# Turning 25 activation tiles by VectorE block transposes and a trip through DRAM in an encoder layer

### What is the reference?

```python
def swiglu_ffn(x, w_in, w_out):                       # w_in 2048 x 11264, w_out 5632 x 2048
    g, u = jnp.split(x @ w_in, 2, axis=-1)
    return (jax.nn.silu(g) * u) @ w_out
...
    m = jax.nn.sigmoid(ga + bga) * ya + jax.nn.sigmoid(gb + bgb) * yb
    return m @ w_out
...
        f1 = swiglu_ffn(rms_norm(h, ffn1_pre_g[l]), ffn1_w_in[l], ffn1_w_out[l])
        h = h + MACARON_W * rms_norm(f1, ffn1_post_g[l])
        mix = hybrid_mixer(rms_norm(h, mix_pre_g[l]), w_in[l], b_gate[l], sink_a[l], rpb_b[l],
                           w_up_a[l], w_up_b[l], w_out[l])
        h = h + rms_norm(mix, mix_post_g[l])
        f2 = swiglu_ffn(rms_norm(h, ffn2_pre_g[l]), ffn2_w_in[l], ffn2_w_out[l])
        h = h + MACARON_W * rms_norm(f2, ffn2_post_g[l])
```

### What does the change do?

Eleven tiles of each feed-forward block and three of the four mixed tiles are no longer turned by TensorE. VectorE transposes the 32x32 blocks of the tile from `tmp` into a staging tile Z; the queue of SyncE stores Z to DRAM scratch (512 KB, 2 KB rows) and fetches it back into Y in four DMAs with 512-byte runs, which puts the blocks in their places. ScalarE and VectorE split MH and ML from Y (SBUF) and not from `tp` (PSUM), about one block of chunks later than before. Store and fetch stand in the same queue as the weight loads, between them. The last mixed tile is turned as before.

```diff
@@ sync
+            def store_blocks(z, units, di):
+                sp.wait_ge(blocks_turned, TT * units + TT * di)
+                sp.dma_start(zscr[:].rearrange("(t p f) -> p t f", t=TT, p=P), z[:, :, :]).then_inc(blocks_stored, 16)
+
+            def fetch_blocks(y, units, di):
+                sp.wait_ge(blocks_stored, 16 * units + 16 * di)
+                for j in range(4):
+                    src = bass.AP(zscr, j * P, [[NB, 32], [32 * NB, TT * 4], [1, P]])
+                    sp.dma_start(y[32 * j:32 * j + 32, :, :].rearrange("p t (i f) -> p (t i) f", i=4), src).then_inc(blocks_landed, 16)
+
+            def load(chunk, weights, chunks, col, more=0, units=None, di=0, at=0, z=Z, y=Y):
                 for k in range(0, chunks, 2):
+                    if units is not None and k == at:
+                        store_blocks(z, units, di)
+                    if units is not None and k == at + 4:
+                        fetch_blocks(y, units, di)
                     piece = (chunk + k) // 2
...
+                with sp.Fori(1, last) as i:
+                    load(c_in + DC, wi, DC, i * NB + DFF, i * (2 * DC), z0, i)
                     load(c_in + 2 * DC, wi, DC, i * NB + NB, i * (2 * DC))
-                load(c_out - DC, wi, DC, 2 * DFF - NB)
+                load(c_out - DC, wi, DC, 2 * DFF - NB, 0, z0 + last)
                 for b in range(OUT_BLOCKS):
-                    load(c_out + b * FC, wo, FC, b * NB)
+                    if b == 0:
+                        load(c_out, wo, FC, 0, 0, z0 + last + 1, 0, 16)
+                    else:
+                        load(c_out + b * FC, wo, FC, b * NB)
@@ scalar
+            def fetched_hi(y, z, dst, first, di=0):
+                act.wait_ge(blocks_landed, 64 * (z + 1) + 64 * di)
+                for t in range(TT):
+                    act.activation(dst[:, bass.ds(first, 4), t * P:(t + 1) * P].rearrange("p a (i s) -> p a i s", i=4),
+                                   y[:, t, :].rearrange("p (i a s) -> p a i s", i=4, a=4), ACT.Copy).then_inc(mt_hi, 1)
...
                     for c in range(DC):
                         split_hi(c_in + DC + c, i * (2 * DC))
+                        if c == 5:
+                            fetched_hi(Y, z0 - 1, MH, i * 4 - 4, i)
                         if c == 8:
-                            silu_gate(b_in, m0, norm, i)
+                            silu_gate(b_in, norm, z0, i)
                     for c in range(DC):
                         split_hi(c_in + 2 * DC + c, i * (2 * DC))
-                        if c == 14:
-                            turned_hi(m0, MH, i * 4, i)
@@ vector
             def gate_times_up(b, norm, di=0):
...
+                dve.wait_ge(acc_freed[b % 2], freed_before(b) + TT + 2 * di)
+                turn_blocks(Z)
+
+            def turn_blocks(z):
+                for t in range(TT):
+                    dve.transpose(z[:, t, :].rearrange("p (j a s) -> p a j s", j=4, a=4),
+                                  tmp[:, t, :].rearrange("p (a j s) -> p a j s", a=4, j=4)).then_inc(blocks_turned, 1)
+
+            def fetched_lo(y, j, hi, lo, first, di=0):
+                for t in range(TT):
+                    dve.wait_ge(mt_hi, TT * j + t + 1 + TT * di)
+                    dve.tensor_tensor(lo[:, bass.ds(first, 4), t * P:(t + 1) * P].rearrange("p a (i s) -> p a i s", i=4),
+                                      y[:, t, :].rearrange("p (i a s) -> p a i s", i=4, a=4),
+                                      hi[:, bass.ds(first, 4), t * P:(t + 1) * P].bitcast(F32).rearrange("p a (i s) -> p a i s", i=4),
+                                      ALU.subtract).then_inc(mt_lo, 1)
@@ tensor, in the loop of ffn
                     for c in range(DC):
-                        if c == 5:
-
-                            pe.wait_ge(acc_freed[(b - 1) % 2], freed_before(b - 1) + TT + 2 * i)
-                            turn_m(m0, i)
                         chunk(c_in + 2 * DC + c, b, XH[:, c, :], XL[:, c, :], c == 0, c == DC - 1, i * (2 * DC))
@@ tensor, ahead of w_out of ffn, and in the up-projection of the mixer
-                        if j == 0 and c == 5:
-                            pe.wait_ge(acc_freed[(b - 1) % 2], freed_before(b - 1) + TT)
-                            turn_m(m0 + last)
...
-                        if u and side == 0 and c == 5:
-                            pe.wait_ge(m_ready, TT * u)
-                            turn_m(M_MIX + u - 1)
```

More of the change, by code:

```diff
@@ L91 @@
 M_F2 = M_MIX + OUT_BLOCKS
+Z_F1 = 0
+Z_MIX = FFN_IN_BLOCKS // 2
+Z_F2 = Z_MIX + OUT_BLOCKS - 1
 QK_HEADS = [(0, 4), (4, 4), (8, 2), (10, 4), (14, 4), (18, 4), (22, 4)]
@@ L197, in layer_kernel @@
         gainsT, _ = place("gainsT", [P, 3 * DC], F32, o_tmp)
+        Z, _ = place("Z", [P, TT, NB], F32, o_yl + 4096)
+        Y, _ = place("Y", [P, TT, NB], F32, o_yl + 8192)
+        Zmix, _ = place("Zmix", [P, TT, NB], F32, o_m)
+        Ymix, _ = place("Ymix", [P, TT, NB], F32, o_m + 4096)
+        zscr = nc.dram_tensor("turned_blocks", [TT * P * NB], F32)
         rscr = nc.dram_tensor("rpb_padded", [B_H * RPB_USED * GRID_W * PADW], F32)
@@ L241, in layer_kernel @@
         m_ready, mt_turned, mt_hi, mt_lo = map(sem, ["m_ready", "mt_turned", "mt_hi", "mt_lo"])
+        blocks_turned, blocks_stored, blocks_landed = map(sem, ["blocks_turned", "blocks_stored", "blocks_landed"])
         qt_turned, qt_act, qt_dve = map(sem, ["qt_turned", "qt_act", "qt_dve"])
@@ L262, in _ @@
         def _(sp):
-            def load(chunk, weights, chunks, col, more=0):
+            def store_blocks(z, units, di):
[7 more added lines that the diff above has]
+            def load(chunk, weights, chunks, col, more=0, units=None, di=0, at=0, z=Z, y=Y):
                 for k in range(0, chunks, 2):
+                    if units is not None and k == at:
+                        store_blocks(z, units, di)
+                    if units is not None and k == at + 4:
+                        fetch_blocks(y, units, di)
                     piece = (chunk + k) // 2
@@ L271, in load, with ffn @@
                     sp.dma_start(raw[:, piece % RAW, :, :], src).then_inc(raw_landed[piece % RAW], 16)
[L273 to L277, removed]
-                    load(c_in, wi, DC, 0)
-                with sp.Fori(1 if begun else 0, DFF // NB - 1) as i:
-                    load(c_in + DC, wi, DC, i * NB + DFF, i * (2 * DC))
+            def ffn(c_in, c_out, wi, wo, z0, begun=0):
+                if not begun:
+                    load(c_in, wi, DC, 0)
+                    begun = DC
+                last = DFF // NB - 1
+                load(c_in + begun, wi[(begun - DC) * P:, :], 2 * DC - begun, DFF)
+                load(c_in + 2 * DC, wi, DC, NB)
+                with sp.Fori(1, last) as i:
+                    load(c_in + DC, wi, DC, i * NB + DFF, i * (2 * DC), z0, i)
                     load(c_in + 2 * DC, wi, DC, i * NB + NB, i * (2 * DC))
-                load(c_out - DC, wi, DC, 2 * DFF - NB)
+                load(c_out - DC, wi, DC, 2 * DFF - NB, 0, z0 + last)
                 for b in range(OUT_BLOCKS):
-                    load(c_out + b * FC, wo, FC, b * NB)
+                    if b == 0:
+                        load(c_out, wo, FC, 0, 0, z0 + last + 1, 0, 16)
+                    else:
+                        load(c_out + b * FC, wo, FC, b * NB)
             sp.dma_start(gainsT[:, :], pre_gains).then_inc(gain_landed, 16)
@@ L297, in _ @@
                 load(C_F1IN + DC + 2 * j - 4, W1I[(2 * j - 4) * P:, :], 2, DFF)
-            ffn(C_F1IN, C_F1OUT, W1I, W1O, DC + 4)
+            ffn(C_F1IN, C_F1OUT, W1I, W1O, Z_F1, DC + 4)
             for b in range(QK_BLOCKS + GATE_BLOCKS):
@@ L301, in _ @@
             for u in range(OUT_BLOCKS):
-                load(C_UP + u * 16, UPA, 8, u * NB)
+                if u < 2:
+                    load(C_UP + u * 16, UPA, 8, u * NB)
+                else:
+                    load(C_UP + u * 16, UPA, 8, u * NB, 0, Z_MIX + u - 1, 0, 0, Zmix, Ymix)
                 load(C_UP + u * 16 + 8, UPB, 8, u * NB)
-            for b in range(OUT_BLOCKS):
+            load(C_WOUT, WOUT, DC, 0, 0, Z_F2, 0, 0, Zmix, Ymix)
+            for b in range(1, OUT_BLOCKS):
                 load(C_WOUT + b * DC, WOUT, DC, b * NB)
-            ffn(C_F2IN, C_F2OUT, W2I, W2O)
+            ffn(C_F2IN, C_F2OUT, W2I, W2O, Z_F2)
             for t in range(TT):
@@ L429, in h_square, with silu_gate @@
                                accum_out=ssq[:, 2 * n, t, j:j + 1]).then_inc(squares_ready, 1)
-            def silu_gate(b, j, norm, di=0):
+            def silu_gate(b, norm, z_before=None, di=0):
                 act.wait_ge(chunk_done, chunks_through(b) + 2 * DC * di)
                 act.wait_ge(rstd_ready, roots_through(norm))
-                act.wait_ge(mt_turned, j + 1 + di)
+                if z_before is not None:
+                    act.wait_ge(blocks_turned, TT * z_before + TT * di)
                 for t in range(TT):
@@ L438, in silu_gate, with turned_hi @@
```

(97 more changed lines are left out.)

### What did one profiled run look like?

One profiled execution on the slowest core, in us unless ns is written; L12 is line 12 of the kernel. 1 busy time (PEld: TensorE's weight loads), 2 busy tenths in 40 slices (PEclk: granted clock), 3 DMA queues, 4 the chain that ended last, 5 costly groups with the idle time before them and its releaser, 6 DMA issues.

```text
span 2077.0 us, 27139 instructions
## 1 busy us (share of the span) xinstructions
PE 2062.9 (99%) x9268; PEld 1707.0 (82%) x9268; DVE 1192.0 (57%) x1878; ACT 1075.7 (52%) x1864; POOL 49.7 (2%) x86
## 2 busy tenths in 40 slices
PE   9999999999999999999999999999999999999998
PEld 7888888888888878888888888888888888888887
DVE  5555555555555565566666666755555555555554
ACT  7454544444444564445555555565555555544443
POOL 1000000000000011110000000000000000000000
PEclk9999999999999999999999999999999999999999
DMA  8666666766666656666666556566666666666664
GB/s 295 196 189 195 193 194 189 201 191 208 193 195 194 205 171 198 196 194 185 178 177 180 187 189 210 176 193 192 183 192 191 191 184 191 191 210 194 193 193 143
DMA packets 205387, 400.84 MB, mean 193 GB/s; under 512 B 13944, under 2 KB 13944, under 8 KB 204928
## 3 DMA queue, kind: packets, MB, share of 16 engines
q1 hardware_dynamic: 200976, 388.05, 60.9%
q0 software_dynamic: 4336, 11.82, 2.8%
HBM read 395.87 MB, written 3.92 MB: 192 GB/s over the span
## 4 chain that ended last, share of the span: by engine, by line
PE 98%; DVE 1%; DMA 0%; ACT 0%; issue 0%; SPq 0%; DVEq 0%; ACTq 0%
PE acc L975 31%; PE acc L977 31%; PE acc L976 31%; PE tp L1052 1%; PE tp L1108 1%; PE tp L1131 1%; PE tp L1119 0%; PE tp L1098 0%; PE tp L1013 0%; DVE tmp L803 0%; DMA raw<-in_ffn_w_in 0%; DMA raw<-in_w_in 0%; DVE WL L633 0%; ACT tmp L428 0%; DVE tmp L805 0%
## 5 line engine op out<-in xcount | busy, mean ns | idle before, releaser
L633 DVE TENSOR_TENSOR WL<-raw,WH 128x512 fp32r<-128x512 f32 x1424 | 977.5, 692 | 846.8 <-ACT WH L401 843.2
L401 ACT ACTIVATE WH<-raw 128x512 fp32r<-128x512 f32 x1424 | 891.1, 631 | 948.7 <-PE acc L977 923.6
L975 PE MATMUL acc<-WH,XH 128*128 128x512 f32 x2032 | 802.3, 395 | 2.7 <-DVE WL L633 2.7
L977 PE MATMUL acc<-WH,XL 128*128 128x512 f32 x2032 | 792.6, 390 | 0.0
L976 PE MATMUL acc<-WL,XH 128*128 128x512 f32 x2032 | 791.7, 390 | 0.0
L975 PEld LDWEIGHTS acc<-WH,XH 128*128 128x128 f32 x2032 | 382.3, 188 | 80.8 <-issue 3.6
L977 PEld LDWEIGHTS acc<-WH,XL 128*128 128x128 f32 x2032 | 382.0, 188 | 80.4
L976 PEld LDWEIGHTS acc<-WL,XH 128*128 128x128 f32 x2032 | 382.5, 188 | 77.5
L975 PE MATMUL acc<-WH,MH 128*128 128x512 f32 x688 | 267.8, 389 | 0.0
L977 PE MATMUL acc<-WH,ML 128*128 128x512 f32 x688 | 267.7, 389 | 0.0
L976 PE MATMUL acc<-WL,MH 128*128 128x512 f32 x688 | 267.6, 389 | 0.0
(11 more groups left out here) (108 smaller groups left out, 725.7 us busy)
## 6 DMA issues: line engine op xcount, KB each, us to landing
raw<-in_ffn_w_in SPq DMA_DIRECT2D x352, 512.0 KB, 3.9
raw<-in_ffn_w_out SPq DMA_DIRECT2D x176, 512.0 KB, 4.6
raw<-in_w_in SPq DMA_DIRECT2D x136, 512.0 KB, 3.8
raw<-in_w_out SPq DMA_DIRECT2D x32, 512.0 KB, 4.4
raw<-in_w_up_a SPq DMA_DIRECT2D x16, 512.0 KB, 4.2
raw<-in_w_up_b SPq DMA_DIRECT2D x16, 512.0 KB, 4.4
gates<-in_b_gate POOLq DMA_DIRECT2D x16, 256.0 KB, 4.8
xT<-in_x_turned SPq DMA_DIRECT2D x4, 512.0 KB, 8.1
```

The costliest lines, as they stand in the source:

```text
L401: act.activation(weight_hi(c), raw[:, c // 2 % RAW, c % 2, :], ACT.Copy).then_inc(hi_ready, 1)
L633: dve.tensor_tensor(weight_lo(c), raw[:, c // 2 % RAW, c % 2, :], weight_hi(c).bitcast(F32), ALU.subtract).then_inc(lo_ready, 1)
L975: pe.matmul(a, hi[:, tok], weight_hi(c), start=first, stop=False)
L977: return pe.matmul(a, lo[:, tok], weight_hi(c), start=False, stop=last)
```

### How fast was the old version?

| | |
|---|---|
| time before, median of 3 runs | 2078.64 us (2077.85 to 2079.09) |
| the profiled execution's own time / its span | 2078.82 us / 2077.0 us |
| TensorE matmul busy | 2062.9 us (99%), 9268 instructions |
| VectorE busy | 1192.0 us (57%) |
| ScalarE busy | 1075.7 us (52%) |
| GpSimd busy | 49.7 us (2%) |
| mean granted TensorE clock | 0.999 |
| DMA | 400.84 MB, mean 193 GB/s; the weights' queue takes 60.9% of 16 engines' span |

### What did the forecast say?

The prediction took TensorE's stream, mostly matmuls, to bound the kernel from end to end. It took off 22.7 us for 25 turns and gave back 0.5 us, forecasting 2056.5 us, with a range of 2052 to 2065 us.

### What happened to the run time?

New time over old: 0.9893, so faster.

The changed kernel takes 2056.15 us (median of 4 runs, 2055.74 to 2056.68) where the kernel before took 2078.24 us in the same comparison: a ratio of 0.9893, 95% interval [0.9881, 0.9906]. That is 22.1 us less. The span of the profiled execution fell from 2077.0 to 2054.9 us.

The account below looks back on a forecast made before the run.

Parts of the forecast that it names:

- What bounds the kernel: TensorE's stream bounds the kernel from end to end; what leaves it comes off the end while weights stay ahead.
- The price of a turn: In TensorE's stream a turn costs about 0.91 us, so taking out 25 turns saves 22.7 us.
- VectorE's work is free: Two block transposes per tile pair on VectorE, estimated at 0.7 to 1.4 us each, lie off the path.
- The trip is free in the loops: Store and fetch take 8 to 12 us, with about nine chunks, 12 us, before the first reader and eight more buffered.
- The 0.5 us given back: Allowance of 0.5 us for the whole kernel, set against the 22.7 us taken off for the turns.
- The strongest counter-argument: Short-packet fetches delay weight loads past the buffer; stalls of 1.2 us in each of 25 trips give 2086 us; slower: 0.04.

### Why was the prediction right, and where it missed?

The prediction was 2056.5 us, and 2056.15 us were measured. The main cause of the 22.1 us is that 25 turns left TensorE's stream, where each, eight 128x128 transposes, had held it for 0.9 us. With 25 turns of a constant tile put back, which wait for nothing and which nobody reads, and with everything else of the change kept, the kernel took 2078.76 us, as the kernel before did (ratio 1.0003, interval [0.9993, 1.0013]). That the forecast was met to 0.35 us is in part luck: the change lost 1.3 to 1.5 us on the way and not the 0.5 us that the prediction gave back, and the traced execution of the changed kernel happened to start 0.87 us quicker.

**What bounds the kernel.** The prediction said that TensorE's stream is the whole path, so that what leaves it comes off the end. Right. In both feed-forward blocks the lead of the changed kernel over the one before grew in even steps of 0.89 to 0.93 us, one for each turn, and by nothing between them; 11 turns gave 10.0 us in either block.

**The price of a turn.** It took 0.91 us, from the distance of two turns in the loop (44.44 us) less 192 matmuls at the pace of their starts (0.2267 us). Right: an iteration took 43.53 us afterwards. Busy times would not have given it. The trace puts 272 ns on each transpose, 2.2 us for eight, but neighbours overlap in the pipeline: from start to start a transpose takes 0.10 us. The Trainium skill, page "TensorE: Matmul & The Clock Gate", section "Part 4: PE-mode transpose", gives about 275 ns for a bf16 128x128 transpose in one kernel's context; the 272 ns here agree with it for float32, as a duration, and a transpose held the stream for about a third of that.

**VectorE's work is free.** Right. The two block transposes of a unit took 691 ns each, just under the estimated 0.7 to 1.4 us, and VectorE's share rose from 57% to 59%. The Trainium skill, page "VectorE: DVE Perf Modes", section "The three transpose paths", says that VectorE transposes only within 32x32 blocks; the transposes of this kernel are of such blocks, no run here tries others, and the trip through DRAM exists to put the blocks in their places.

**The trip is free in the loops.** Right, though not by its estimate in every unit. From the store's issue to the last landing it took 10.2 us in the median of the 25 (9.2 to 15.8), where 8 to 12 were estimated; the first reader came 14.2 us after the store's issue in the median (13.5 to 18.1), and in every unit behind the landing. With both DMAs left out in every unit the kernel took 2056.03 us against 2056.15.

**The 0.5 us given back: mis-sized, and for one tile the argument was wrong.** The prediction said that nine chunks lie between a trip's issue and its first reader and that eight more split chunks are buffered before TensorE starves. That holds where TensorE waits for the tile much later. For the third mixed tile TensorE's program waits ahead of the first matmul of the output projection, eight chunks before the first that reads the tile, and its split stands behind chunk 5 of that projection in the programs of ScalarE and VectorE, which run at most eight chunks ahead. ScalarE waited 2.57 us for a weight load queued behind the fetches, the tile's copy waited behind that load, and TensorE paused 1.06 us, 1.3 us with the slower matmuls behind the pause. With the split two chunks earlier the pause was gone in the trace (0.22 us from start to start), and with the trip left out 0.14 us of it remained. That is the 1.3 us missing in the mixer, where three turns gave 1.44 us and not 2.7. Moving TensorE's wait to the chunk that reads the tile was not tried. In the sum 25 x 0.91 = 22.75, less 1.3 for the pause, less 0.2 in the mixer's input projection and attention (a place where the six traces differ by more than that), plus 0.87 from a quicker start of the profiled execution of the changed kernel, makes the 22.1 us between the two traces.

**The strongest counter-argument was the right one to fear.** It was that fetches in short packets delay the weight loads behind them. At the size of the change the delay reached TensorE once, for 1.1 us. With every trip doubled the kernel took 2071.46 us, 15.3 us over the changed kernel; in its trace TensorE paused 2.5 us once in a feed-forward block and 7.7 us ahead of the output projection, each time behind weight loads for which ScalarE waited 5 to 7 us at a time. Behind the longer pause the granted clock was 0.50 for some 5 us, which cost 2.5 us more. How much longer than one trip the loops could bear is not measured finely, and where the other executions of that kernel lost up to 5.5 us more is open; their mean granted clock, 0.995 to 0.997, points to more time at the lower level.

### What carries over to other kernels?

Where one engine's stream is the whole path, price an instruction in it by start-to-start distances, best as the length of a loop iteration less the rest at its own pace; its duration can be off by a factor of nearly three, as here (272 ns against 0.10 us). Work moved to a memory trip is free as long as its reader stands far enough behind, but check the unit whose reader is nearest, what stands ahead of it in the copying engines' programs, and where the reading engine waits: here that wait stood eight chunks ahead of the first chunk that needs the tile. Transfers that share a queue with a steady stream of loads are paid for by the loads behind them: count the buffer of those, not only the trip's own slack.

### What did the runs show of the hardware?

A 128x512 float32 transpose in 32x32 blocks took 691 ns on VectorE, as much as its subtraction of the same size (691 ns). In these traces TensorE did not take up its pace at once after a short pause or a turn: the first matmul behind a turn started 0.32 us ahead of the next, and a few more ran at 0.23 us, before 0.2267 us was back; that is 0.12 of the 0.91 us that a turn costs.

The first matmuls of an execution ran mostly 0.43 us apart: 12 starts in the trace of the kernel before and 8 in that of the changed one, and this makes most of the 0.87 us by which the two profiled executions differ at the start. It is TensorE's lower clock. In the changed kernel TensorE did 16 transposes and then stood idle for 2.8 us; the first two starts of its matmuls were still 0.31 and 0.23 us ahead of the next, and the slow ones behind them fall into a stretch with a granted clock of 0.50:

```profile
core 0: us, PE busy (x) PEld busy (x) DVE busy (x) ACT busy (x) POOL busy (x), PEclk, DMA share, GB/s
8.90:11.50 2.60, 2.60 (x8) 1.98 (x6) 0.48 (x2) 0.81 (x2) 0.00 (x0) 0.50 1.03 411
13.00:20.00 7.00, 7.00 (x33) 5.77 (x32) 5.89 (x13) 5.99 (x13) 0.00 (x0) 1.00 1.05 388
```

In the trace of the kernel before, the record of the granted clock begins only at 13.4 us, where the slow starts end; that they were the lower level too is read from their distance. With every trip doubled the same distance, 0.43 us at a granted clock of 0.50, followed the pause of 7.7 us.
